# Seven of the sixteen w_ff2 blocks are requested from ScalarE's DMA queue instead of SyncE's

## The chip, the cores and the metric

The kernel runs on eight cores of one Trainium2 chip, every core doing one eighth of the sequence and all of them reading the same weights. The metric is the device time in microseconds of the slowest core. A profiled execution gives each core's span, from its first to its last instruction; the reported time of that execution is a little longer than its longest span. The engines of a core are TensorE (PE, with its weight load PEld), VectorE (DVE), ScalarE (ACT), GpSimd (POOL) and SyncE (SP). SP computes nothing here: it issues DMAs.

## What is computed

One layer of a hybrid encoder: a token-mixing part with three branches, then a squared-ReLU MLP, then a last RMSNorm. The change lies in the weights of the MLP's second product:

```python
D_MODEL, SEQ, FFN_HIDDEN = 1024, 512, 4096      # fp32 throughout

def reference(x, mem, w_in, ..., w_out, w_ff1, w_ff2, ...):
    mem_n = rms_norm(mem, mem_norm_g)
    h = rms_norm(x, norm1_g[l])
    proj = h @ w_in[l]
    o_ret, o_pool, o_mem = ...                   # retention, pooling, memory attention
    merged = gate_r * o_ret + gate_p * o_pool + gate_m * o_mem
    x = x + merged @ w_out[l]
    h = rms_norm(x, norm2_g[l])
    x = x + jnp.square(jax.nn.relu(h @ w_ff1[l])) @ w_ff2[l]
    return rms_norm(x, final_norm_g)
```

## The kernel before

**The weight stream.** All weights are laid out in HBM as one stream of 76 blocks of 1 MB each (128 partitions of 8 KB), in the order in which TensorE uses them. They pass through a ring of SBUF slots: ten slots at first, and six more (`JOINING`) as other tiles are done with; from block 44 on the ring has 16 slots, and block n takes the slot of block n - 16 (`BEFORE[n]`). Stages are runs of blocks. The last ones are `out` (blocks 40 to 43), `ff1_0` to `ff1_3` (44 to 59, four each, w_ff1), `ff2` (60 to 71), `ff2_0` (72, 73) and `ff2_1` (74, 75), the last sixteen being w_ff2. Block 75 is asked for in four quarters.

**Who asks for a block.** In the kernel before it is SP alone, in `load_blocks`, in the order of the stream. Ahead of each DMA (line 344; 347 for the last three quarters) SP waits until the slot's old block has been used (line 340, semaphore `block_used`, which TensorE raises behind a block's last matmul). The DMA raises the slot's own semaphore `raw_in`, on which TensorE's first matmul of the block waits.

**Who uses it.** `project` (line 402) does a block as four fp32 matmuls of 512 columns, each recorded as two, so eight rows to a block; the last four blocks go by line 682 in 256 columns, sixteen rows to a block. TensorE's order is fixed in the code. Between the blocks of ff1_1, ff1_2 and ff1_3, behind the second block of each, it transposes the hidden group before (`turn_hidden(g)`, line 413). ScalarE squares that transposed group into `hidT[g]` (`square_hidden(g)`, line 817), which ff2 needs. So `square_hidden(0)` can run once block 49 has been used, `square_hidden(1)` after 53, `square_hidden(2)` after 57, `square_hidden(3)` after 61.

**The end.** When block 75 has been used, a chain of short steps of DVE, PE and ACT (lines 1119 to 833) adds the residual, norms and stores.

Of the kernel before, what the change touches and what calls it, by code (L numbers as in the profile page):

```python
# [57 lines left out]
STAGES, BLOCKS = {}, 0  # L58
# [13 lines left out]
def ring_plan():  # L72

    slot, uses, before = [], [], []
    queue, joined = [(None, j) for j in range(RING)], RING
    times = [0] * SLOTS
    for n in range(BLOCKS):
        if n in JOINING:
            old, j = None, joined
            joined += 1  # L80
        else:
            old, j = queue.pop(0)
        slot.append(j)
        uses.append(times[j])
        before.append(old)
        times[j] += 1
        queue.append((n, j))
    return slot, uses, before


SLOT_OF, USES_OF, BEFORE = ring_plan()

BANK_USES = ([f"xt{t}{c}" for t in range(TT) for c in range(2)] + [f"k{i}" for i in range(HEADS)]
             + ["qm", "gate_r", "qmT"] + [f"mt{t}{c}" for t in range(MT) for c in range(2)] + ["gate_p"]
# [14 lines left out]
def used_count(n):  # L109

    return n + 1 - sum(b <= n for b in KEY_BLOCKS)


def encoder_kernel(nc, x_rot, mem, stream, params, cos_d, sin_d, band_d,
                   grp_d, gain_rows_d, sel_d, out):
    ctx = ExitStack()
    with ctx:
# [6 lines left out]
        def sb(name, width, dtype=FP32, parts=P):  # L124

            offset = -(-top[0] // 32) * 32
            top[0] = offset + 4 * width
            return at(name, offset, width, dtype, parts)
# [17 lines left out]
        def sem(name):  # L146
            return ctx.enter_context(nc.semaphore(name))
# [8 lines left out]
        ring = [sb(f"ring{s}", BLOCK) for s in range(RING)]  # L156
# [106 lines left out]
        raw_in = [sem(f"raw_in{s}") for s in range(SLOTS)]  # L263
# [6 lines left out]
        block_used, keys_done, mem_keys_done = sem("block_used"), sem("keys_done"), sem("mem_keys_done")  # L270
# [29 lines left out]
        def psum(name):  # L300
            return bank[BANK_OF[name][0]]
# [5 lines left out]
        def full(name):  # L307

            stage = BY_BLOCKS.get(name, name)
            if stage in STAGES:  # L310
                first, count = STAGES[stage]
                return block_used, used_count(first + count - 1)
            if name[0] == "k":
                return keys_done, int(name[1]) + 1
            if name[:2] == "mk":
                return mem_keys_done, int(name[2]) + 1
            b = BANK_OF[name][0]
            counted = [u for u in BANK_USES if BANK_OF[u][0] == b and u not in STAGES and u not in BY_BLOCKS
                       and u[0] != "k" and u[:2] != "mk"]
            return bank_full[b], counted.index(name) + 1  # L320
# [7 lines left out]
        @block.sync  # L328
        def _(sp):
            def load_blocks(stage):  # L330
                first, count = STAGES[stage]
                for n in range(first, first + count):

                    old = BEFORE[n]
                    if n in JOINING:
                        sp.wait_ge(*full(JOINING[n]))
                    elif old in KEY_BLOCKS:
                        sp.wait_ge(chunks_split, 4 * (KEY_BLOCKS.index(old) + 1))
                    elif old is not None:
                        sp.wait_ge(block_used, used_count(old))  # L340

                    slot, landed = ring[SLOT_OF[n]], raw_in[SLOT_OF[n]]
                    whole = HALF if n == BLOCKS - 1 else BLOCK
                    sp.dma_start(slot[:, 0:whole], stream[n][:, 0:whole]).then_inc(landed, 16)  # L344
                    for kk in range(1, BLOCK // whole):
                        c = slice(kk * whole, (kk + 1) * whole)
                        sp.dma_start(slot[:, c], stream[n][:, c]).then_inc(tail_in[kk], 16)

            for t in range(TT):
                sp.dma_start(x_nat[:, t, :], x_rot[t * P:(t + 1) * P, :]).then_inc(rows_in[t], 16)  # L350
            load_blocks("k")
            sp.dma_start(cos[0:P // 2, :], cos_d).then_inc(rope_in, 16)
            sp.dma_start(sin[P // 2:P, :], sin_d).then_inc(rope_in, 16)
            load_blocks("qm")
            for t in range(MT):
                sp.dma_start(mem_nat[:, t, :], mem[t * P:(t + 1) * P, :]).then_inc(rows_in[TT + t], 16)
            for dst, src in ((band[0:NEAR, :], band_d), (grp[:, :], grp_d)):
                sp.dma_start(dst, src).then_inc(late_in, 16)
            for stage in list(STAGES)[2:]:
                if stage == "out":  # L360

                    sp.wait_ge(GT_ready, 4)
                    for dst, src in ((gain_rows[:, :], gain_rows_d), (sel[:, :], sel_d)):
                        sp.dma_start(dst, src).then_inc(final_in, 16)
                load_blocks(stage)
            sp.dma_start(out[:, HALF // 2:], y[:, HALF // 2:])._wait_ge(y_ready[1], 1).then_inc(stored[1], 16)
            sp.wait_ge(stored[1], 16)
            sp.wait_ge(stored[0], 16)
# [329 lines left out]
        def _(act):  # L698
# [116 lines left out]

            def square_hidden(g):
                act.activation(hidT[g][:, :], psum(f"hidT{g}")[:, :], ACT.Square)._wait_ge(*full(f"hidT{g}")).then_inc(hidT_ready, 1)  # L817

            square_hidden(0)
            act.activation(gain_f[:, :], psum("gain_f")[:, :], ACT.Copy)._wait_ge(*full("gain_f")).then_inc(gain_set, 1)  # L820
            for g in range(1, FF_GROUPS):
                square_hidden(g)
# [454 lines left out]
```

## Time and profile before

| what | value |
|---|---|
| time, median of 2 runs (lowest to highest) | 267.76 us (266.71 to 268.8) |
| the profiled execution's own time | 268.27 us |
| its longest span (core 6, to which the profile belongs) | 266.5 us |
| spans of the cores | 262.1 to 266.5 us |
| TensorE matmul busy, share of the span | 212.3 us, 80% |
| read from HBM | 83.47 MB, 314 GB/s over the span |
| SP's DMA queue, share of 16 DMA engines | 94.2% |

The profiled execution's time is 1.8 us above its longest span, and 0.5 us above the median. Times in rows are counted from the start of core 6's span. A row of the timeline gives a start, a duration, the instruction and, in brackets, how long the engine had been idle and what ended that.

### The profile page before, as it was taken

The page shows a single profiled execution, that of the slowest core. Times are in us where ns is not written, and L with a number is a line of the kernel's source. Part 1 is how long each engine was busy: PE and PEld are TensorE (multiplying, and loading weights), DVE is VectorE, ACT ScalarE, POOL GpSimd, SP SyncE. Part 2 cuts the span into 40 slices and gives each one's busy share as a digit, 9 for nine tenths or more (in the row PEclk, how much of TensorE's full clock was granted, in tenths as well). Part 3 has the DMA queues.
Part 4 walks back from the last instruction along what each step waited for, and adds up shares of the span by engine and source line. Part 5 has one row for each costly group of instructions (what it writes and reads, how often), then busy time and mean ns, then how long its engine had stood idle before and what let it go on. Part 6 is the DMA issues. An engine that isn't in the chain of part 4 may idle for free.

```text
span 266.5 us, 3141 instructions; the slowest of 8 cores (262.1 to 266.5 us)
## 1 busy us (share of the span) xinstructions
PE 212.3 (80%) x1174; PEld 113.0 (42%) x1174; DVE 74.3 (28%) x150; ACT 58.1 (22%) x97; POOL 12.6 (5%) x23
## 2 busy tenths in 40 slices
PE   0749999998699999999999988566776766655763
PEld 0738874351699333896955232112121212111232
DVE  0576778952344310231620222010101010000112
ACT  2565628750445251101000011000000003000001
POOL 2111007110000000000100000000000000000000
PEclk9989999999799999999999999999999999999999
DMA  5999999999999999999999999999999999999921
GB/s 136 298 307 346 305 344 326 339 320 350 328 325 334 342 330 330 333 332 332 336 333 339 337 336 346 338 337 331 330 337 348 328 347 322 334 343 325 333 118 41
DMA packets 13093, 83.92 MB, mean 315 GB/s; under 512 B 1604, under 2 KB 1942, under 8 KB 3480
## 3 DMA queue, kind: packets, MB, share of 16 engines
q1 hardware_dynamic: 12792, 83.59, 94.2%
q8 instruction: 9, 0.15, 0.2%
q10 hardware_dynamic: 288, 0.15, 0.2%
q14 instruction: 4, 0.03, 0.0%
HBM read 83.47 MB, written 0.26 MB: 314 GB/s over the span
## 4 chain that ended last, share of the span: by engine, by line
DMA 39%; PE 35%; SPq 19%; DVE 3%; issue 1%; ACT 1%; DVEq 0%; ACTq 0%
DMA ring<-in_stream 39%; SPq L344 18%; PE bank L402 9%; PE bank L427 6%; PE bank L431 6%; PE bank L430 6%; PE bank L463 3%; PE bank L522 3%; PE bank L682 1%; PE bank L510 1%; DVE wk_lo L873 1%; ACT wk_hi L726 1%; SPq L350 1%; DVE decay L930 1%; DVE far L928 0%
## 5 line engine op out<-in xcount | busy, mean ns | idle before, releaser
L402 PE MATMUL bank<-ring,h2T 128*64 128x512 f32 x128 | 31.0, 605 | 16.1 <-DMA ring<-in_stream 15.7
L402 PE MATMUL bank<-ring,h_near 128*64 128x512 f32 x160 | 35.4, 595 | 1.0 <-DMA ring<-in_stream 1.0
L402 PE MATMUL bank<-ring,hidT 128*64 128x512 f32 x96 | 23.2, 605 | 13.6 <-DMA ring<-in_stream 13.6
L402 PEld LDWEIGHTS bank<-ring,h2T 128*64 128x64 f32 x128 | 7.8, 136 | 35.7 <-DMA ring<-in_stream 26.6
L402 PEld LDWEIGHTS bank<-ring,h_near 128*64 128x64 f32 x160 | 11.1, 137 | 23.4 <-issue 20.5
L402 PEld LDWEIGHTS bank<-ring,hidT 128*64 128x64 f32 x96 | 5.8, 136 | 30.4 <-DMA ring<-in_stream 23.5
L427 PE MATMUL bank<-hr_hi,wk_hi 128*128 128x512 f32 x32 | 13.2, 414 | 4.1 <-DVE wk_lo L873 4.1
L1100 DVE TENSOR_SCALAR relu<-bank 128x512 f32<-128x512 f32 x4 | 2.8, 691 | 47.1 <-PE bank L402 47.1
L873 DVE SCALAR_TENSOR_TENSOR wk_lo<-ring,params,wk_hi 128x512 fp32r<-128x512 f32 x16 | 11.5, 749 | 15.2 <-ACT wk_hi L726 14.9
L726 ACT ACTIVATE wk_hi<-ring,params 128x512 fp32r<-128x512 f32 x16 | 11.1, 719 | 18.8 <-PE bank L431 9.4
L431 PE MATMUL bank<-hr_hi,wk_lo 128*128 128x512 f32 x32 | 13.2, 412 | 0.0
L430 PE MATMUL bank<-hr_lo,wk_hi 128*128 128x512 f32 x32 | 13.1, 409 | 0.0
L817 ACT ACTIVATE hidT<-bank 128x512 f32<-128x512 f32 x4 | 2.4, 597 | 48.0 <-PE bank L413 48.0
L476 PE MATMUL bank<-ident,x_nat 128*128 128x128 f32 x32 | 5.7, 352 | 8.1 <-DMA x_nat<-in_x_rot 8.1
L427 PE MATMUL bank<-mr_hi,wk_hi 128*128 128x256 f32 x32 | 9.9, 310 | 2.6 <-DVE wk_lo L873 2.6
L1116 DVE SCALAR_TENSOR_TENSOR x<-bank,inv_ms,x 128x512 f32<-128x512 f32 x1 | 0.7, 749 | 36.7 <-PE bank L402 36.7
L430 PE MATMUL bank<-mr_lo,wk_hi 128*128 128x256 f32 x32 | 9.7, 304 | 0.0
L431 PE MATMUL bank<-mr_hi,wk_lo 128*128 128x256 f32 x32 | 9.7, 303 | 0.0
L682 PE MATMUL bank<-ring,hidT 128*64 128x256 f32 x64 | 7.6, 384 | 2.5 <-DMA ring<-in_stream 2.5
L427 PE MATMUL bank<-wk_hi,hr_hi 128*128 128x256 f32 x32 | 9.2, 286 | 0.0
L430 PE MATMUL bank<-wk_lo,hr_hi 128*128 128x256 f32 x32 | 9.1, 283 | 0.0
L431 PE MATMUL bank<-wk_hi,hr_lo 128*128 128x256 f32 x32 | 9.1, 283 | 0.0
(183 smaller groups left out, 297.7 us busy)
## 6 DMA issues: line engine op xcount, KB each, us to landing
ring<-in_stream SPq DMA_DIRECT2D x75, 1024.0 KB, 30.6
x_nat<-in_x_rot SPq DMA_DIRECT2D x4, 512.0 KB, 8.2
mem_nat<-in_mem SPq DMA_DIRECT2D x2, 512.0 KB, 27.2
ring<-in_stream SPq DMA_DIRECT2D x4, 256.0 KB, 26.0
grp<-in_grp SPq DMA_DIRECT2D x1, 256.0 KB, 25.8
cos<-in_cos_table SPq DMA_DIRECT2D x1, 128.0 KB, 14.0
sin<-in_sin_table SPq DMA_DIRECT2D x1, 128.0 KB, 15.1
out<-y SPq DMA_DIRECT2D x1, 128.0 KB, 1.8
```

What stands on the lines that cost most here:

```text
L344: sp.dma_start(slot[:, 0:whole], stream[n][:, 0:whole]).then_inc(landed, 16)
L402: last = pe.matmul(dst[half * TOK:(half + 1) * TOK, :], lhs(k), w[:, c:c + HALF], start=k == 0, stop=k == 2 * count - 1)
L427: ins = pe.matmul(dst, wh, xh, start=first, stop=False)
L430: pe.matmul(dst, wh, xl, start=False, stop=False)
L431: return pe.matmul(dst, wl, xh, start=False, stop=last)
L463: last = pe.matmul(psum(uses[i])[half * TOK:(half + 1) * TOK, 0:width], lhs(k, head), w[:, c:c + width], start=k == 0, stop=k == KD - 1)
L476: last = pe.transpose(psum(name)[:, j * P:(j + 1) * P], rows[:, t, f:f + P], ident[:, :])
L522: last = pe.matmul(psum("pool")[0:NEAR, :], hN[:, k, :], w[:, kk * S:(kk + 1) * S], start=k == 0, stop=k == KD - 1)
L682: last = pe.matmul(psum(name)[half * TOK:(half + 1) * TOK, 0:width], hidden((FF_GROUPS - 1) * KD + j), w[:, c:c + width], start=j == 0, st ...
L726: act.activation(wk_hi[:, (q % CHUNKS) * S:(q % CHUNKS + 1) * S], ring[SLOT_OF[n]][:, (q % 4) * S:(q % 4 + 1) * S], ACT.Copy, scale=gain[: ...
L873: dve.scalar_tensor_tensor(out=wk_lo[:, c], in0=ring[SLOT_OF[n]][:, (q % 4) * S:(q % 4 + 1) * S], scalar=gain[:, k:k + 1], in1=r32(wk_hi[: ...
L1100: dve.tensor_scalar(relu[g % 2][:, :], psum(name)[:, :], 0.0, None, ALU.max).then_inc(relu_set, 1)
```

## The change

Blocks 61, 63, 65 (`BY_ACT[0]`), 67, 69 (`BY_ACT[1]`) and 71, 73 (`BY_ACT[2]`) are left out of SP's order. ScalarE asks for them, each after the same wait on `block_used` that SP would have made, directly behind `square_hidden(0)`, `(1)` and `(2)`. The slots, TensorE's order and the numbers of bytes are the same. Line numbers move by 5 to 9 (line 344 becomes 350, line 817 becomes 823; the new DMA is line 826).

```diff
+FF2 = STAGES["ff2"][0]
+BY_ACT = {0: (FF2 + 1, FF2 + 3, FF2 + 5), 1: (FF2 + 7, FF2 + 9), 2: (FF2 + 11, FF2 + 13), 3: ()}
...
             def load_blocks(stage):
                 first, count = STAGES[stage]
                 for n in range(first, first + count):
-
+                    if any(n in taken for taken in BY_ACT.values()):
+                        continue
                     old = BEFORE[n]
...
             def square_hidden(g):
                 act.activation(hidT[g][:, :], psum(f"hidT{g}")[:, :], ACT.Square)._wait_ge(*full(f"hidT{g}")).then_inc(hidT_ready, 1)
+                for n in BY_ACT[g]:
+                    act.wait_ge(block_used, used_count(BEFORE[n]))
+                    act.dma_start(ring[SLOT_OF[n]][:, :], stream[n]).then_inc(raw_in[SLOT_OF[n]], 16)
```

SP's last stretch before, from block 60 (slot 10, `ring10_60`; the second number is only part of a tile's name) to block 70 (slot 12):

```order
L344 DMA ring10_60<-in_stream 128x2048
L344 DMA ring11_62<-in_stream 128x2048
L344 DMA ring8_51<-in_stream 128x2048
L344 DMA ring9_52<-in_stream 128x2048
L344 DMA ring0_43<-in_stream 128x2048
L344 DMA ring1_44<-in_stream 128x2048
L344 DMA ring2_45<-in_stream 128x2048
L344 DMA ring3_46<-in_stream 128x2048
L344 DMA ring4_47<-in_stream 128x2048
L344 DMA ring5_48<-in_stream 128x2048
L344 DMA ring12_65<-in_stream 128x2048
```

The same stretch of SP now, from block 60 to the first quarter of block 75 (slot 7):

```order
L350 DMA ring10_60<-in_stream 128x2048
L350 DMA ring8_51<-in_stream 128x2048
L350 DMA ring0_43<-in_stream 128x2048
L350 DMA ring2_45<-in_stream 128x2048
L350 DMA ring4_47<-in_stream 128x2048
L350 DMA ring12_65<-in_stream 128x2048
L350 DMA ring14_67<-in_stream 128x2048
L350 DMA ring6_49<-in_stream 128x2048
L350 DMA ring7_50<-in_stream 128x512
```

Behind block 60 SP asks for 62, 64, 66, 68, 70, 72, 74 and 75. ScalarE's instructions in the MLP before:

```order
L817 ACTIVATE hidT0_71<-bank2 128x512
L820 ACTIVATE gain_f_82<-bank3 128x512
L817 ACTIVATE hidT1_72<-bank5 128x512
L817 ACTIVATE hidT2_73<-bank7 128x512
L817 ACTIVATE hidT3_74<-bank1 128x512
L823 ACTIVATE warm_root_153<-eps_f_152 128x2
```

And now, with blocks 61, 63, 65, then 67, 69, then 71, 73 (slots 11, 9, 1, then 3, 5, then 13, 15):

```order
L823 ACTIVATE hidT0_71<-bank2 128x512
L826 DMA ring11_62<-in_stream 128x2048
L826 DMA ring9_52<-in_stream 128x2048
L826 DMA ring1_44<-in_stream 128x2048
L829 ACTIVATE gain_f_82<-bank3 128x512
L823 ACTIVATE hidT1_72<-bank5 128x512
L826 DMA ring3_46<-in_stream 128x2048
L826 DMA ring5_48<-in_stream 128x2048
L823 ACTIVATE hidT2_73<-bank7 128x512
L826 DMA ring13_66<-in_stream 128x2048
L826 DMA ring15_68<-in_stream 128x2048
L823 ACTIVATE hidT3_74<-bank1 128x512
```

The seven DMAs moved from one queue to the other; nothing else changed its place.

## Rows read from the trace of the kernel before

**Rows 1.** The page: engines, DMA in 40 slices, SP's queue, the chain.

```profile
PE 212.3 (80%) x1174; PEld 113.0 (42%) x1174; DVE 74.3 (28%) x150; ACT 58.1 (22%) x97; POOL 12.6 (5%) x23
...
DMA  5999999999999999999999999999999999999921
GB/s 136 298 307 346 305 344 326 339 320 350 328 325 334 342 330 330 333 332 332 336 333 339 337 336 346 338 337 331 330 337 348 328 347 322 334 343 325 333 118 41
...
q1 hardware_dynamic: 12792, 83.59, 94.2%
...
DMA 39%; PE 35%; SPq 19%; DVE 3%; issue 1%; ACT 1%; DVEq 0%; ACTq 0%
```

**Rows 2.** Stretches: length, busy us of each engine, PEclk, DMA share, GB/s.

```profile
67.00:72.00 5.00, 2.93 (x13) 2.93 (x14) 2.08 (x3) 2.52 (x4) 0.00 (x0) 0.71 0.97 323
...
200.00:240.00 40.00, 25.71 (x112) 6.83 (x108) 1.38 (x2) 2.68 (x4) 0.00 (x0) 1.00 1.00 337
```

**Rows 3.** PE in order of time: blocks 50, 53, 57, a transpose, 63, 65 to 70, 74 with 75.

```profile
183.35 1.94 PE L402 MATMUL bank<-ring,h2T 128*64 128x512 f32 x8 [0.84 <-DMA ring<-in_stream]
...
193.25 1.94 PE L402 MATMUL bank<-ring,h2T 128*64 128x512 f32 x8 [2.02 <-DMA ring<-in_stream]
...
205.83 1.94 PE L402 MATMUL bank<-ring,h2T 128*64 128x512 f32 x8 [1.73 <-DMA ring<-in_stream]
207.69 0.66 PE L413 MATMUL bank<-ident,relu 128*128 128x128 f32 x4
...
225.01 1.94 PE L402 MATMUL bank<-ring,hidT 128*64 128x512 f32 x8 [1.87 <-DMA ring<-in_stream]
...
230.54 1.94 PE L402 MATMUL bank<-ring,hidT 128*64 128x512 f32 x8 [0.80 <-DMA ring<-in_stream]
234.21 1.94 PE L402 MATMUL bank<-ring,hidT 128*64 128x512 f32 x8 [1.73 <-DMA ring<-in_stream]
236.93 1.94 PE L402 MATMUL bank<-ring,hidT 128*64 128x512 f32 x8 [0.78 <-DMA ring<-in_stream]
239.98 1.94 PE L402 MATMUL bank<-ring,hidT 128*64 128x512 f32 x8 [1.11 <-DMA ring<-in_stream]
243.54 1.94 PE L402 MATMUL bank<-ring,hidT 128*64 128x512 f32 x8 [1.62 <-DMA ring<-in_stream]
247.19 1.94 PE L402 MATMUL bank<-ring,hidT 128*64 128x512 f32 x8 [1.72 <-DMA ring<-in_stream]
...
257.99 3.67 PE L682 MATMUL bank<-ring,hidT 128*64 128x256 f32 x32 [0.57 <-DMA ring<-in_stream]
```

**Rows 4.** The ring's DMA issues from 130 us on, and in the first 6 us: ns min/median/max.

```profile
L344 SPq DMA_DIRECT2D ring<-in_stream x33: 562/2561/8017, 127.7 to 229.5; - x33
...
L344 SPq DMA_DIRECT2D ring<-in_stream x2: 672/690/707, 3.3 to 4.0; - x2
```

**Rows 5.** The chain in order of time: SP's issue of block 74 to its landing.

```profile
221.42 36.53 DMA ring<-in_stream
```

**Rows 6.** ScalarE in order of time: the first square, and its own small load `params` at the start.

```profile
182.55 0.60 ACT L817 ACTIVATE hidT<-bank 128x512 f32<-128x512 f32 x1 [18.23 <-PE bank L413]
...
1.08 0.40 ACTq L699 DMA_DIRECT2D params<-in_params  x1
```

**Rows 7.** DMA queues from 2 to 8 us: packets, MB, share of 16 engines.

```profile
q1 hardware_dynamic: 331, 1.24, 81.4%
q10 hardware_dynamic: 144, 0.02, 2.3%
```

**Rows 8.** PE running without waits, and around its longest wait for the stream.

```profile
41.78 13.95 PE L402 MATMUL bank<-ring,h_near 128*64 128x512 f32 x64
...
64.55 1.94 PE L402 MATMUL bank<-ring,h_near 128*64 128x512 f32 x8 [0.38 <-DMA ring<-in_stream]
69.07 0.58 PE L427 MATMUL bank<-mr_hi,wk_hi 128*128 128x256 f32 x1 [2.58 <-DVE wk_lo L873]
...
72.22 0.40 PE L431 MATMUL bank<-mr_hi,wk_lo 128*128 128x256 f32 x1
```

## The prediction, made before the changed kernel ran

> **What bounds the kernel now.** I read the page first. The matmul row says 80% busy, but the row of DMA stands at 9 tenths or more from the second slice to the third last, and SP's queue q1 takes 94.2% of all 16 DMA engines' time [rows 1]. The chain of waits is 39% DMA and 19% SP's issuing, 35% PE [rows 1]. So this is a kernel bound by its weight stream; the question is whether PE ever falls behind it. In the MLP it does not: from 200 to 240 us the DMA share is 1.00 at 337 GB/s while PE is busy 25.71 of 40 us [rows 2]. PE's timeline shows the same block by block: each block's eight matmuls take 1.94 us, and ahead of nearly every one PE was idle 0.8 to 2.0 us for the stream [rows 3]. From block 50 at 183.35 to block 74 at 257.99 there are 24 blocks in 74.6 us, 3.11 us each. I call the start of block k in these rows **slot k**: the moment by which the stream has delivered k blocks. Slots 63 and 65 to 70 stand in [rows 3].
>
> At the end 74 and 75 arrive almost together: PE does both in one run of 3.67 us from 257.99 without a wait [rows 3]. Its end is 261.66, and the span ends 4.8 us later.
>
> **SP's own issuing.** Its DMA issues take 2.56 us at the median and up to 8.02 us late in the program, but 0.69 us in the first 6 us, when its queue is empty [rows 4]. SP is held by a full queue: block 74 is issued from 221.42 on and lands 36.53 us later [rows 5], and 36.5 / 3.11 is eleven to twelve blocks in flight, though the ring has slots for sixteen. An issuer that saves issuing time saves nothing; the queue never runs dry.
>
> **The change, part by part.**
> (a) *SP loses seven issues.* They cost no time now, as the queue is full, so nothing is gained. SP reaches 74 and 75 earlier, and may then wait for 58 and 59 to be used, but with 59, 60, 62, 64, 66, 68, 70 and 72 queued, some 25 us of work. Cost 0.
> (b) *ScalarE gains seven waits and issues.* The waits are met on arrival: 65 needs block 49, 69 needs 53, 73 needs 57, and those are used before the transposes that the squares wait for. An issue costs between 0.69 us (empty queue) and 8.02 us (full queue) [rows 4]; ScalarE's queue is empty, so I take 0.7, 2.1 us for three. Behind them stand the copy of gain_f and the next square, whose inputs come 12 us and more later. Even at 8.02 us each the three last 24 us, and hidT0 itself is made before them. Cost 0, except that at 8 us each the blocks arrive later, which the rivals take up.
> (c) *The order of arrival.* This is the term that counts. The seven blocks used to stand at the end of a FIFO of eleven; now they stand at the head of an empty queue. The only place where both queues work in the trace is the start: ScalarE's `params`, issued at 1.08 us [rows 6] beside SP's backlog, has all its 144 packets between 2 and 8 us among 331 of SP's [rows 7]. So q10 does not wait behind q1; a share of somewhere between a third and a half of the packets is what these rows bear out, and I take one to one. The packets of the ring blocks are equal in both queues, so bytes are shared as packets are.
>
> The Trainium skill speaks to the share that the rows leave open (DMA: Bandwidth & Descriptors, section "Queues, rings and completion order"): each DMA engine goes round the queues that have work, a packet of each in turn. By that rule it is a half and the sum is the one below; by a third it would be the first rival's.
>
> The sum of bytes and the rate stay, so delivery k still ends at slot k; only which block it is changes. ScalarE's first square ends at 182.55 + 0.60 = 183.15 [rows 6]; with issue and first bytes the three blocks begin at about 185, slot 50.6. At half rate SP's 51 then comes at slot 51.4, 52 at 53.4, 53 at 55.4, while 61, 63, 65 arrive by 56.6, far too early. Square 1 follows 53 by 1.94 (use), 0.66 (transpose), 0.60 (square) and about 2 us (issue, first bytes), 5.2 us in all; 67 and 69 then share slots 56.9 to 60.9: 54 at 57.1, 55 at 59.1, 56 at 61, 57 at 62. Square 2 and its issues, 5.2 us on, put 71 and 73 from 63.5 to 67.5: 58 at 63, 59 at 64.5, **60 at 66.5**, 62 at 68. After that all is SP's: 64 at 69, 66 at 70, 68 at 71, 70 at 72, 72 at 73, 74 at 74, 75 last. PE is 3 to 7 blocks behind its old place, and that alone costs nothing: the stream is what it waits for. But from slot 66.5 it has 16 blocks to do instead of ten, and every second one is there already.
> (d) *PE catching up.* Free of waits PE does 64 matmul rows, eight blocks, in 13.95 us, 1.74 a block [rows 8], and the last two in 3.67 [rows 3]; I take 1.73 and 0.2 for the end of the pipe. Two blocks, 3.46 us, now use up one slot of 3.11 us, so PE is the bound from here on. 60 comes at about 235.6 (between 234.21 and 236.93), 60 and 61 end at 239.1, a transpose brings 239.7. 62 is there at 239.98: end 243.44; 64 at 243.54: end 247.00; 66 at 247.19 [rows 3]. Then ten blocks without a wait: 247.19 + 17.3 + 0.2 = 264.7, against 261.66 before. **+3.0 us.** With 60 only at slot 67 (236.93) the run is 236.93 + 16 x 1.73 + 0.6 + 0.2 = 265.4, +3.7.
> (e) *PE's clock.* While the queues share, PE gets a block every 6.2 us and idles 4.3 us in each. Before, it was idle 2.58 us at 69.07, and the granted clock was 0.71 over 67 to 72 [rows 2, 8]: matmuls ran at the lower level of 1.2 GHz from 69.07 to past 72.22, where one still takes 0.40 us [rows 8], about 3.2 us, which costs 1.6 us against 2.4 GHz. A wait of 2.02 us among blocks (193.25) cost nothing, as that block still took 1.94 [rows 3]. So I expect 60 and perhaps 61 slow, +1.7 us: 61 and the transpose end at 241.4 instead of 239.7, past the 239.98 of block 62, and then 14 blocks make 241.4 + 24.2 + 0.2 = 265.8. **+4.1 us**; with 60 at 236.93 it is +5.4. Below 59 low clock costs nothing, since 3.5 us a block fits in 6.2.
> The tail is unchanged. Sum: between +3.0 and +5.4, and I take +4.1. On the profiled execution 268.27 + 4.1 = 272.4; it stands 0.5 above the median of 267.76, so I forecast **271.8 us** (+1.5%). A measurement of this kernel tells 2%, 5.4 us, from no change.
>
> **Rivals.**
> *R1, not slower: ScalarE's blocks do not get ahead.* If issues on ScalarE are held as SP's are (up to 8.02 us [rows 4]), or its packets are served well below one to one, 60 comes near its old place and the catching up begins with fewer blocks in hand. Worked out for a share of one packet in three: 60 comes at slot 64.7, 68 at 70.7, 70 at 72, and PE ends at 252.05 + 6 x 1.73 + 0.2 = 262.7, +1.1. Fully in the old order it is 0. So 267.8 to 268.9 on the median. For it: the long issues [rows 4]. Against: the 144 packets [rows 7]. The Trainium skill (DMA: Bandwidth & Descriptors, section "Issuing engines are not separate DMA queues") says that DMAs of both engines run on the same 16 DMA engines and a second issuer only saves issuing time. By that rule alone the change is worth 0, 268.3. Chance 0.2.
> *R2, slower by over 2%: the shared stretch delivers less.* If two queues on one engine lose x% of rate over the 75 us from slot 50 on, the end moves by 0.75 us per percent beyond the forecast; with +4.1 it passes 5.4 us from 1.7% on. At 3% it is +6.4: 274.2 on the median. For it: nothing here shows the two queues with large packets; between 2 and 8 us the rate is low, but that is the start. The late end of (e), +5.4, lies here too. Chance 0.2.
> *R3: the two queues deliver more.* The best slice of the page is 350 GB/s [rows 1] against 337; 2% would give back 1.5 us: +2.6, 270.4. To be faster than before by anything it would need 5.5%, faster by 2% over 12%, which no stretch shows. Chance 0.1, of it 0.03 for faster by 2%.
> *R4: the DMAs stay where they were.* Excluded by the order of instructions.
> The forecast itself has 0.5, of which a fifth above +5.4.
>
> **The numbers.** Faster 0.03, same 0.67, slower 0.30. The range takes in R1 and most of R2: 267.4 to 274.6.
>
> **What would show each step.** (c): q10 carries some 7.3 MB; PE's starts of 51 to 60 come in gaps of 6 us with three, two and two blocks early, block 60 starts near 235; DMA share stays 1.00. (d): from 60 on PE hardly waits, its end is at 264.7 to 267, and the chain of waits ends in some 25 us of PE instead of DMA. (e): a PEclk below 1 between 185 and 240. (b): issues on ScalarE of 0.7 us. The forecast is wrong if block 60 still starts by 217, if the stream ends earlier or later than 258, or if PE waits again after block 66.

## The result and the profile after

| | before | changed |
|---|---|---|
| median | 268.32 us (14 runs, 266.71 to 269.3) | 270.52 us (15 runs, 268.98 to 274.0) |
| profiled execution | 268.27 us, longest span 266.5 us | 270.05 us, longest span 268.3 us |
| cores' spans | 262.1 to 266.5 us | 264.2 to 268.3 us |
| ratio, 95% interval | | 1.0081 (1.0052 to 1.011) |

The changed kernel is slower by 2.2 us. That is clear of the measurement's noise here and below the 2% that counts as a change. In some executions two or more cores of a die show a granted clock of 0.81 to 0.88 from beginning to end: executions in which one die is over 1% longer for it are left out of the ratios, and the median span of the cores above 0.89 stands beside each ratio of the experiments.

The page after, as in [rows 1]: PE, the granted clock, DMA, GB/s, both queues, the chain.

```profile
PE 219.6 (82%) x1174; PEld 116.3 (43%) x1174; DVE 74.3 (28%) x150; ACT 58.2 (22%) x97; POOL 12.5 (5%) x23
...
PEclk9977999999999999999999999999657957997999
DMA  5999999999999999999999999999999999999911
GB/s 128 305 310 349 313 336 336 327 320 336 305 347 322 349 333 349 324 329 335 333 329 332 349 313 358 331 340 338 340 336 340 341 322 336 337 330 340 312 64 39
...
q1 hardware_dynamic: 11784, 76.25, 86.1%
q10 hardware_dynamic: 1296, 7.49, 8.2%
...
PE 39%; DMA 30%; SPq 22%; DVE 3%; another core or an unknown queue 2%; issue 1%; ACT 1%; DVEq 0%; ACTq 0%
```

7.3 MB have moved to q10 and the DMA engines are as full as before, at the same rate. In the chain PE has gone from 35% to 39% and DMA from 39% to 30%. The granted clock has holes from slice 29 on, where before it had none:

```profile
PEclk9989999999799999999999999999999999999999
```

Four stretches, the second as in [rows 2]: the rate has stayed (337 GB/s before, 334 now), the clock has not (1.00 before, 0.82 now, down to 0.53 in the stretches where blocks come 6 us apart).

```profile
183.00:200.00 17.00, 10.35 (x29) 2.79 (x30) 0.69 (x1) 0.60 (x1) 0.00 (x0) 0.72 1.01 340
200.00:240.00 40.00, 25.63 (x91) 7.08 (x89) 1.38 (x2) 3.28 (x5) 0.00 (x0) 0.82 1.00 334
...
190.00:197.00 7.00, 4.06 (x12) 0.91 (x10) 0.00 (x0) 0.00 (x0) 0.00 (x0) 0.53 1.00 334
...
218.00:225.00 7.00, 6.06 (x18) 1.79 (x18) 0.00 (x0) 0.49 (x1) 0.00 (x0) 0.54 1.00 348
```

PE in order of time on core 6, as in [rows 3]: blocks 50 to 57 one by one with the two transposes, then 58 and 59, 60 and 61, a transpose, 62 and 63, 64 to 71, 72 to 75.

```profile
181.00 1.94 PE L408 MATMUL bank<-ring,h2T 128*64 128x512 f32 x8 [0.55 <-DMA ring<-in_stream]
184.18 1.94 PE L408 MATMUL bank<-ring,h2T 128*64 128x512 f32 x8 [1.25 <-DMA ring<-in_stream]
...
189.70 3.08 PE L408 MATMUL bank<-ring,h2T 128*64 128x512 f32 x8 [2.53 <-DMA ring<-in_stream]
195.72 3.68 PE L408 MATMUL bank<-ring,h2T 128*64 128x512 f32 x8 [2.94 <-DMA ring<-in_stream]
199.33 1.12 PE L419 MATMUL bank<-ident,relu 128*128 128x128 f32 x4
203.61 3.33 PE L408 MATMUL bank<-ring,h2T 128*64 128x512 f32 x8 [3.16 <-DMA ring<-in_stream]
208.84 1.94 PE L408 MATMUL bank<-ring,h2T 128*64 128x512 f32 x8 [1.91 <-DMA ring<-in_stream]
215.13 3.68 PE L408 MATMUL bank<-ring,h2T 128*64 128x512 f32 x8 [4.34 <-DMA ring<-in_stream]
219.75 3.68 PE L408 MATMUL bank<-ring,h2T 128*64 128x512 f32 x8 [0.94 <-DMA ring<-in_stream]
223.36 1.12 PE L419 MATMUL bank<-ident,relu 128*128 128x128 f32 x4
224.41 3.68 PE L408 MATMUL bank<-ring,h2T 128*64 128x512 f32 x16
228.68 3.65 PE L408 MATMUL bank<-ring,hidT 128*64 128x512 f32 x16 [0.59 <-DMA ring<-in_stream]
232.26 0.66 PE L419 MATMUL bank<-ident,relu 128*128 128x128 f32 x4
234.79 3.65 PE L408 MATMUL bank<-ring,hidT 128*64 128x512 f32 x16 [1.88 <-DMA ring<-in_stream]
240.88 15.65 PE L408 MATMUL bank<-ring,hidT 128*64 128x512 f32 x64 [2.43 <-DMA ring<-in_stream]
256.36 7.08 PE L688 MATMUL bank<-ring,hidT 128*64 128x256 f32 x64
```

Blocks 52 to 56 come about 6 us apart, not 3. Odd blocks from 61 on are never waited for. The last wait for the stream ends at 240.88, and behind it PE does twelve blocks in one run of 22.6 us to 263.4; before, it waited last at 257.99 and had two blocks left [rows 3]. That run is the new end of the kernel. The chain shows the same, with PE's two last pieces 22.6 us long in place of a DMA:

```profile
240.88 15.65 PE bank L408 x64
256.53 6.93 PE bank L688 x64
```

ScalarE, as in [rows 6], and its DMA issues by the ring's view: 0.33 to 0.59 us each, 11.0 to 23.9 us from issue to landing.

```profile
180.49 0.60 ACT L823 ACTIVATE hidT<-bank 128x512 f32<-128x512 f32 x1 [17.99 <-PE bank L419]
180.54 1.51 ACTq L826 DMA_DIRECT2D ring<-in_stream  x3
...
200.54 1.01 ACTq L826 DMA_DIRECT2D ring<-in_stream  x2
...
224.56 0.90 ACTq L826 DMA_DIRECT2D ring<-in_stream  x2
```

```profile
L826 ACTq DMA_DIRECT2D ring<-in_stream x7: 334/477/587, 180.5 to 225.0; - x7
...
DMA to landing us min/median/max: 11.0/17.1/23.9
```

The queues between 190 and 197 us, while 61, 63 and 65 come, as in [rows 7]:

```profile
q1 hardware_dynamic: 162, 1.20, 53.3%
q10 hardware_dynamic: 159, 1.14, 46.5%
```

ScalarE's first packets come later than its issues: the issue for 71 starts at 224.56, and q10 has no packet between 226 and 228 us and 5 between 228 and 229.

SP waits 52.9 us for used blocks, up to 11.5 us at once, against 32.9 and 6.6 us before: it gets to blocks 74 and 75 early. As the rate shows, its queue has work meanwhile.

```profile
SPq L346 <- PE bank L408: 52.9, 23, 11.5
```

### The profile page after: what moved, and what is told of

It reads as the page before. It is cut to its first block, busy times and chain, and to the rows that moved or that the text cites. A ratio compares the mean times of both kernels' runs of the same rounds, so it can differ in the third digit from the quotient of the medians.

```text
span 268.3 us, 3141 instructions; the slowest of 8 cores (264.2 to 268.3 us)
## 1 busy us (share of the span) xinstructions
PE 219.6 (82%) x1174; PEld 116.3 (43%) x1174; DVE 74.3 (28%) x150; ACT 58.2 (22%) x97; POOL 12.5 (5%) x23
## 3 DMA queue, kind: packets, MB, share of 16 engines
q10 hardware_dynamic: 1296, 7.49, 8.2%
## 4 chain that ended last, share of the span: by engine, by line
PE 39%; DMA 30%; SPq 22%; DVE 3%; another core or an unknown queue 2%; issue 1%; ACT 1%; DVEq 0%; ACTq 0%
DMA ring<-in_stream 30%; SPq L350 21%; PE bank L408 16%; PE bank L433 5%; PE bank L436 5%; PE bank L437 5%; PE bank L688 3%; PE bank L528 3%; PE bank L516 1%; DVE wk_lo L882 1%; ACT wk_hi L732 1%; SPq L356 1%; PE bank L469 1%; DVE decay L939 1%
## 5 line engine op out<-in xcount | busy, mean ns | idle before, releaser
L408 PE MATMUL bank<-ring,h2T 128*64 128x512 f32 x128 | 38.6, 735 | 23.3 <-DMA ring<-in_stream 22.9
L408 PEld LDWEIGHTS bank<-ring,h2T 128*64 128x64 f32 x128 | 9.1, 156 | 48.0 <-DMA ring<-in_stream 35.7
L408 PEld LDWEIGHTS bank<-ring,hidT 128*64 128x64 f32 x96 | 7.0, 145 | 20.2 <-issue 13.3
L882 DVE SCALAR_TENSOR_TENSOR wk_lo<-ring,params,wk_hi 128x512 fp32r<-128x512 f32 x16 | 11.5, 749 | 12.9 <-ACT wk_hi L732 12.6
L732 ACT ACTIVATE wk_hi<-ring,params 128x512 fp32r<-128x512 f32 x16 | 11.1, 719 | 16.6 <-PE bank L437 8.8
L482 PE MATMUL bank<-ident,x_nat 128*128 128x128 f32 x32 | 6.5, 384 | 7.5 <-DMA x_nat<-in_x_rot 7.5
L433 PE MATMUL bank<-mr_hi,wk_hi 128*128 128x256 f32 x32 | 9.2, 286 | 2.3 <-DVE wk_lo L882 2.3
L433 PEld LDWEIGHTS bank<-hr_hi,wk_hi 128*128 128x128 f32 x32 | 6.7, 208 | 6.5 <-DVE wk_lo L882 5.0
L482 PEld LDWEIGHTS bank<-ident,x_nat 128*128 128x128 f32 x32 | 5.6, 204 | 8.1 <-DMA x_nat<-in_x_rot 8.1
L437 PE MATMUL bank<-mr_hi,wk_lo 128*128 128x256 f32 x32 | 9.1, 283 | 0.0
L436 PE MATMUL bank<-mr_lo,wk_hi 128*128 128x256 f32 x32 | 9.1, 283 | 0.0
```

Of the source, the lines that this page charges most:

```text
L408: last = pe.matmul(dst[half * TOK:(half + 1) * TOK, :], lhs(k), w[:, c:c + HALF], start=k == 0, stop=k == 2 * count - 1)
L433: ins = pe.matmul(dst, wh, xh, start=first, stop=False)
L436: pe.matmul(dst, wh, xl, start=False, stop=False)
L437: return pe.matmul(dst, wl, xh, start=False, stop=last)
L482: last = pe.transpose(psum(name)[:, j * P:(j + 1) * P], rows[:, t, f:f + P], ident[:, :])
L732: act.activation(wk_hi[:, (q % CHUNKS) * S:(q % CHUNKS + 1) * S], ring[SLOT_OF[n]][:, (q % 4) * S:(q % 4 + 1) * S], ACT.Copy, scale=gain[: ...
```

## The experiments

Twelve runs of ten kernels, each timed beside the kernel before on the same chip. On these two chips (e5 to e10 on one, e1 to e4, e11 and e12 on the other) the kernel before takes 264.3 to 264.5 us, and the changed kernel was run on both. The two theories: **order** (blocks that come early push back those that are wanted, and TensorE is left with more work behind the stream) and **two queues** (sharing costs delivered rate). The last column is the median span of cores above 0.89 of the clock, less that of before beside it.

| run | what | ratio (95%) | cores, us |
|---|---|---|---|
| e5 | changed | 1.0082 (1.0051 to 1.0112) | +2.0 |
| e10 | changed | 1.0114 (1.0076 to 1.0151) | +1.9 |
| e12 | changed | 1.0098 (1.0065 to 1.0131) | +2.3 |
| e2 | one queue, early order | 1.0207 (1.0179 to 1.0234) | +5.0 |
| e1 | all seven behind square 2 | 1.0121 (1.0092 to 1.015) | +0.8 |
| e3 | only 71, 73 | 1.0073 (1.0048 to 1.0097) | +0.8 |
| e6 | only 61 to 69 | 1.0000 (0.9972 to 1.0028) | -0.1 |
| e7 | changed, half of PE's work in 60 to 70 | 1.0022 (0.9998 to 1.0046) | +0.7 |
| e8 | before, the same half left out | 0.9986 (0.9958 to 1.0014) | -0.2 |
| e4 | changed, zero matmuls in 52 to 59 | 1.0126 (1.0096 to 1.0157) | +2.3 |
| e9 | the same, and in 61, 63 | 1.0144 (1.011 to 1.0177) | +2.7 |
| e11 | changed, a few in 61, 63 alone | 1.0099 (1.007 to 1.0128) | +2.0 |

**e5, the changed kernel beside the controls.** No edit.

> The changed kernel once more, so that it is timed against the same runs of before as the three beside it. Ratio 1.005 to 1.012 as on record; the median span of the cores at full clock 3 to 4 us above that of before.

As expected, but for the cores: +2.0 us where 3 to 4 were expected. Behind the last wait PE had 12 blocks to do in four cores, which took 22.6 and 22.3 us in two (0 and 7) and 21.0 and 21.3 in the others (1 and 3), and 14 or 16 blocks in the other four.

**e2, order without a second queue.**

```diff
 # the kernel before
+EARLY = {"ff1_3": (56, 57, 61, 63, 65, 58, 67, 69, 59), "ff2": (71, 73, 60, 62, 64, 66, 68, 70),
+         "ff2_0": (72,), "ff2_1": (74, 75)}
...
-                for n in range(first, first + count):
+                for n in EARLY.get(stage, range(first, first + count)):
```

> SP's queue alone, as before, but SP asks in the order in which the changed kernel's blocks arrived: 56, 57, 61, 63, 65, 58, 67, 69, 59, 71, 73, 60, 62, 64, 66, 68, 70, 72, 74, 75. Theory of order: slower than before by as much as the changed kernel or more, ratio 1.006 to 1.018, as block 60 comes only at the place of block 67 and 16 blocks are left for TensorE. Theory of two queues: no change, ratio 1.000, since only one queue is used.

2.07% slower with one queue. PE of its slowest core, from blocks 58 and 59 on:

```profile
212.10 3.68 PE L405 MATMUL bank<-ring,h2T 128*64 128x512 f32 x8 [10.15 <-DMA ring<-in_stream]
221.38 3.68 PE L405 MATMUL bank<-ring,h2T 128*64 128x512 f32 x8 [5.60 <-DMA ring<-in_stream]
231.17 6.14 PE L405 MATMUL bank<-ring,hidT 128*64 128x512 f32 x16 [6.11 <-DMA ring<-in_stream]
...
237.83 17.39 PE L405 MATMUL bank<-ring,hidT 128*64 128x512 f32 x80
255.04 7.08 PE L685 MATMUL bank<-ring,hidT 128*64 128x256 f32 x64
```

After 231.17 PE waits for nothing: all sixteen blocks in 31.0 us. So a second queue is not needed for a loss: order alone makes one, and a larger one than I had put down (1.006 to 1.018). It is not the changed kernel's own order, as the expectation has it. There 61, 63 and 65, asked for from 180.54 us on and landed within 23.9 us of their issue, are in before block 55 is used, and on core 6 block 60 starts at 228.68, when 71 and 73, issued from 224.56 on and never landed in under 11.0 us, are still to come. In e2 block 60 stands behind all seven, so that 16 blocks are left behind it; and 60 and 61 run at the lower clock, 6.14 us instead of 3.65. The 2.07% are therefore not a measure of what order costs the changed kernel.

**e1, two queues, nearly in order.**

```diff
-BY_ACT = {0: (FF2 + 1, FF2 + 3, FF2 + 5), 1: (FF2 + 7, FF2 + 9), 2: (FF2 + 11, FF2 + 13), 3: ()}
+BY_ACT = {0: (), 1: (), 2: tuple(FF2 + j for j in (1, 3, 5, 7, 9, 11, 13)), 3: ()}
```

> All seven odd blocks are still ScalarE's, but it asks for all of them only behind square_hidden(2), when block 57 has been used. Both queues then share from about block 59 on, and the order of arrival is nearly that of use (60, 61, 62, 63, ...). Theory of order (what costs time is that the seven blocks arrive too early, which leaves TensorE 12 to 16 blocks to do behind the stream's pace): back to the time before, ratio 0.997 to 1.004, PE waits for the stream up to the last blocks, PEclk 1.00. Theory of two queues (sharing itself costs delivered rate): slower than before as the changed kernel is, ratio about 1.008, GB/s below 330 while both queues work.

By its time this missed: 1.0121 lies far outside the 0.997 to 1.004 of the theory of order. The cores at full clock are only 0.8 us above before, where those of the changed kernel are 2.3 us above on the same chip (e12), although both queues share for some 45 us. From 205 to 250 us core 2 got 334 GB/s, so "below 330" is refuted:

```profile
205.00:250.00 45.00, 29.04 (x116) 8.19 (x112) 1.44 (x2) 2.08 (x3) 0.00 (x0) 0.92 1.00 334
```

Its PE still gets the blocks by twos and waits in between, up to four blocks before the end:

```profile
237.78 5.30 PE L408 MATMUL bank<-ring,hidT 128*64 128x512 f32 x16 [2.54 <-DMA ring<-in_stream]
243.78 3.65 PE L408 MATMUL bank<-ring,hidT 128*64 128x512 f32 x16 [0.69 <-DMA ring<-in_stream]
249.96 7.13 PE L688 MATMUL bank<-ring,hidT 128*64 128x256 f32 x64 [2.52 <-DMA ring<-in_stream]
```

The time is set by the cores with the low clock, 8 of 32 here: one of them is the slowest core of every execution, and their median span is 265.3 us, where in the kernel before such cores take 261.4. The slowest core at full clock takes 262.6 to 263.6 us, as against 261.9 to 263.1 for the slowest core of before. So e1 speaks for order by its cores at full clock only; why the others lose more here than in the changed kernel (263.4 us in e12) stays open.

**e3 and e6, the two parts of the change alone.** `BY_ACT = {0: (), 1: (), 2: (FF2 + 11, FF2 + 13), 3: ()}` and `{0: (FF2 + 1, FF2 + 3, FF2 + 5), 1: (FF2 + 7, FF2 + 9), 2: (), 3: ()}`.

> Only blocks 71 and 73 are ScalarE's, asked for behind square_hidden(2). Theory of order with the last pair as the culprit (71 and 73 share the queue just when 60, 62 and 64 are wanted): PE then runs at the stream's pace to block 70 and has one block more than before in hand at the end, +0.8 us, ratio 1.000 to 1.005. If instead any block on a second queue costs the same, two sevenths of the change: ratio 1.002; if the sharing behind block 59 is the whole cost, ratio 1.008.

> Blocks 61, 63, 65, 67 and 69 are ScalarE's; 71 and 73 stay with SP. These five arrive as early as in the changed kernel, but nothing shares the queue behind block 57. Theory of the backlog at the end (what counts is how many blocks TensorE has to do in the last part of the stream): SP's 60 and later blocks come at full pace, TensorE's surplus is worked off by block 70, median span within 1 us of before, ratio 0.999 to 1.004. Rival (each early block costs alike, by the clock or by the second queue): five sevenths of the change, +2.3 us, ratio 1.006 to 1.009.

Five of the seven blocks, with the clock holes and the 6 us gaps, cost nothing: ratio 1.0000. The other two cost 0.73% alone, against 0.98% for all seven on the same chip (e12); that is more than the 0.5% I had allowed and far above two sevenths. By the median core it is 0.8 us, as expected, of 2.3: the slowest core lost more than the middle one. PE at the end of e6, where it catches up by block 71 and waits again for 72, 73 and 74:

```profile
230.01 17.39 PE L408 MATMUL bank<-ring,hidT 128*64 128x512 f32 x80
247.79 1.95 PE L688 MATMUL bank<-ring,hidT 128*64 128x256 f32 x16 [0.39 <-DMA ring<-in_stream]
250.50 1.95 PE L688 MATMUL bank<-ring,hidT 128*64 128x256 f32 x16 [0.76 <-DMA ring<-in_stream]
253.04 3.67 PE L688 MATMUL bank<-ring,hidT 128*64 128x256 f32 x32 [0.59 <-DMA ring<-in_stream]
```

and of e3, which keeps the stream's pace until it is given 70 and finds 71 there too, six blocks from the end:

```profile
246.72 1.94 PE L408 MATMUL bank<-ring,hidT 128*64 128x512 f32 x8 [0.84 <-DMA ring<-in_stream]
249.39 3.65 PE L408 MATMUL bank<-ring,hidT 128*64 128x512 f32 x16 [0.73 <-DMA ring<-in_stream]
252.87 7.08 PE L688 MATMUL bank<-ring,hidT 128*64 128x256 f32 x64
```

In all eight cores of e6 PE's last wait is for block 74 or so and its last run 3.7 to 4.4 us, as before; in e3 it is 10.6 us in six cores, 11.1 and 14.0 in the two others. The rival that each early block costs alike (1.006 to 1.009 for e6) is refuted.

**e7 and e8, less work for TensorE.** In `project`, for both kernels:

```diff
                     for kk in range(2):
+                        if kk and 60 <= n < 71:
+                            continue
```

> The changed kernel without the second half of the products of blocks 60 to 70 (the sum of ff2 leaves them out; every block is still loaded and waited for). TensorE then needs 0.9 instead of 1.73 us for each of these eleven. Theory of the backlog: TensorE no longer falls behind the stream, the time returns to that of before, ratio 0.995 to 1.003, and PE waits for the stream up to block 72 or later. Rival (the two queues deliver less or later): still 1.005 or more, with PE waiting at the end.

> The kernel before with the same half products left out, as the control: it is bound by the stream there, so no change, ratio 0.998 to 1.002, by every theory. If it is faster, TensorE was part of the bound before, and the difference of the two half kernels counts.

With half of TensorE's work in 60 to 70 left out (the sum of ff2 lacks it) the changed kernel loses 0.22%, barely to be told from nothing, and PE waits for the stream again near the end; the same cut leaves the kernel before where it was. Nothing was changed in the DMAs, so this is the direct evidence that most of the lost time is TensorE's backlog. What is left, 0.0036 between the two, lies at the edge of both intervals; by the median core it is 0.9 us of the 2.0. The backlog is not quite gone either: four cores of e7 have two blocks to do behind their last wait, as before, but four have 4 to 5.5. Whether that is all of the rest was not tried.

```profile
247.71 2.79 PE L410 MATMUL bank<-ring,hidT 128*64 128x512 f32 x12 [1.46 <-DMA ring<-in_stream]
250.51 3.67 PE L690 MATMUL bank<-ring,hidT 128*64 128x256 f32 x32
254.94 3.67 PE L690 MATMUL bank<-ring,hidT 128*64 128x256 f32 x32 [0.76 <-DMA ring<-in_stream]
```

**e4, e9 and e11, the clock.** Matmuls with zero weights, added to the same sum in `project`. VectorE sets the weights (`scores`) to zero, and PE waits for that once ahead of `ff1_2`:

```diff
+                        for half in range(2 * (kk == 0 and 52 <= n < 60)):    # e9: or n in (61, 63); e11: n in (61, 63)
+                            for again in range(2):                            # e11: range(1)
+                                pe.matmul(dst[half * TOK:(half + 1) * TOK, :], scores[:, 0:TOK],
+                                          w[:, again * HALF:(again + 1) * HALF], start=False, stop=False)
```

> The changed kernel, with four more matmuls of zero weights (64 columns of weights, 512 columns of data) added to each of the blocks 52 to 59, in TensorE's idle time there; the sums stay the same. Theory of the clock (1.5 us of the cost is the granted clock of 0.76 when the last run of 12 blocks begins at 240.88 us): PEclk stays near 1.00 from 190 to 246, the last run takes 21.0 us instead of 22.5, ratio to before about 1.003. Rival (the clock falls anyway in the waits of 1.9 and 2.4 us ahead of blocks 62 and 64, which get no extra work, or the clock does not matter because of another bound): ratio about 1.008 as in the changed kernel. If the added 8 x 0.86 us of work delay TensorE, it is slower than the changed kernel.

> The changed kernel with the zero matmuls of the earlier clock experiment (blocks 52 to 59) and the same four on blocks 61 and 63 too, so that the waits ahead of 62 and 64 come behind more work. There, half of the cores still had a granted clock below full in their last run of 12 blocks (22.6 us against 20.9). Theory: with these the last run is 20.9 us in nearly every core and the ratio falls below that of the changed kernel beside it by up to 0.004. Rival: the fall of the clock costs only the cores that have it, other cores set the time, and the ratio stays that of the changed kernel (within 0.002). A backlog from the added work would show as no wait ahead of block 64 and a later end.

> The changed kernel again, beside the clock experiment on the same chip: ratio 1.005 to 1.012, last runs of 12 blocks or more at the end of every core, 20.9 us where the clock is full and up to 22.6 where it is not.

> The changed kernel with only two zero matmuls (four rows, 0.86 us) on each of the blocks 61 and 63, and none elsewhere: the first two clock experiments had added 1.73 us a block, twice what was meant, and the second made TensorE itself the bound from 213 us on. The added 0.86 us fit in the waits of 1.7 to 2.4 us ahead of 62 and 64. Theory: the wait ahead of 64 shrinks to about 1.5 us, the clock is kept in the last run (20.9 us in nearly all cores), ratio lower than that of the changed kernel beside it by 0.001 to 0.004. Rival: the fall of the clock depends on the long waits of blocks 51 to 60 and comes anyway in some cores, or other cores set the time: no difference beyond the interval.

> The changed kernel, beside the last clock experiment on one chip: ratio 1.005 to 1.012; some cores with a last run of 22 us or more instead of 20.9.

None of the three made the kernel faster. I had sized the filler wrongly: four such matmuls are eight rows and 1.94 us (1.73 in a run), not 0.86:

```profile
214.03 1.94 PE L414 MATMUL bank<-ring,scores 128*64 128x512 f32 x8
```

In e4 the clock was higher, and yet the waits ahead of 64 stayed (1.6 to 2.6 us in seven cores) and three cores had the last run at 22.6 us (not half of them, as the expectation of e9 says). In e9 the clock of the slowest core was full from 220 us on, but TensorE had too much to do: in the eight cores its last wait is at 207 to 214 us and it works 43 to 49 us without one. The ratio is 1.0144 against 1.0114 for the changed kernel beside it (e10, where the last runs are of 12 or 14 blocks, those of 12 at 20.9 us in five cores and 22.4 in one). In e11, sized as meant, the last runs of 12 blocks are 20.9 to 21.1 us in the four cores that keep a high clock throughout; but so they are in the changed kernel beside it (20.9 to 21.0 us in the four cores that end with such a run; I had expected 22 and more in some), and the ratios are equal, 1.0099 and 1.0098. So what the clock adds to the *time* stays open: no filler took it away cleanly. What it costs a core that has the hole in its last run is read directly, inside one execution: 20.9 or 21.0 us for the twelve blocks in six cores of the profiled changed kernel and 22.6 in core 6, its slowest. Core 7 has such a hole too, in a last run of 14 blocks: 26.2 us, where 14 at 1.74 us are 24.4.

## Why the prediction held, and where its steps did not

The forecast was +4.1 us, 271.8 us, with a range of 267.4 to 274.6; measured are 270.52 us and +2.2, so the forecast change is nearly twice the measured one. That the two times stand only 1.3 us apart is in part luck: over 14 runs the kernel before is at 268.32 us, 0.6 above the 267.76 from which the forecast set out.

*(a) and (b), issuing.* Right. The stream's rate stayed and ScalarE's issues took 0.33 to 0.59 us (0.7 assumed). SP waits longer for used blocks, and its queue never runs dry. One reading was off and cost nothing: the input of the copy of gain_f comes 6 us behind the first square, not 12 (ScalarE was idle 6.1 us ahead of it, at 187.21).

*(c), the order of arrival.* Right in kind: 51, 52 and 53 start at 184.18, 189.70 and 195.72, and the share between the queues is near one to one (159 packets to 162 from 190 to 197 us). What the Trainium skill says of the DMA engines going round their queues packet by packet (DMA: Bandwidth & Descriptors, section "Queues, rings and completion order") agrees with that. What the Trainium skill says of issuing engines (DMA: Bandwidth & Descriptors, section "Issuing engines are not separate DMA queues") agrees for the bytes: the rate of both queues together is that of one, 334 GB/s against 337. The time that R1 drew from it, no change, did not come, because the order of arrival changed.
The sizes were off. Block 60 was to come at about 235.6; with block 50 at 181.00 instead of 183.35, that is 233.3. It came at 228.68. Two steps lie behind it. One is "Below 59 low clock costs nothing": on core 6 block 57 took 3.68 us instead of 1.94 and the transpose 1.12 instead of 0.66, so `square_hidden(2)` ran at 224.51, 2.2 us later for it, and 71 and 73 were asked for that much later. The other is "about 2 us (issue, first bytes)": ScalarE's packets for 71 came more than 3.4 us behind the start of its issue. On core 4, where 57 and the transpose ran at full clock, they came some 4 us behind it, and block 60 still started 48.9 us behind block 50, not 52.3. SP had the whole rate until the packets came, and 59 and 60 came ahead. The half rate fell on 62 and 64 instead, which came at 234.79 and 240.88.

*(d), the catching up.* Right, and the cause of most of the loss: e7 against e8 shows it. On core 6 the free run starts at block 64, not 66, 12 blocks instead of 10, at 1.74 us a block as taken (13.95 + 7.08 less overlap, 20.9 us in the cores at full clock).

*(e), the clock.* It fell in the shared stretch as foreseen, but what it costs was put in the wrong place. On four of the eight cores (0, 1, 4, 5) blocks 60 and 61 did run slow, as foreseen, and it cost nothing there, since PE still waited for 64 afterwards (0.7 to 2.4 us). Core 4:

```profile
229.33 5.35 PE L408 MATMUL bank<-ring,hidT 128*64 128x512 f32 x16 [3.16 <-DMA ring<-in_stream]
```

On core 6 block 60 ran at full clock (3.65 us for two); its hole lies behind 240.88 and costs 22.6 - 20.9 = 1.7 us, the size forecast for the slow blocks, in another place. Core 7's hole does not show in its time from block 50 to PE's end, 80.4 us.

*The sum.* On core 6, from the start of block 50 to PE's end, it was 261.66 - 183.35 = 78.3 us before and is 263.4 - 181.0 = 82.4 now: +4.1. That is the forecast's value by luck, as the parts of (c), (d) and (e) had moved against each other. But the time rose by 2.2, and the cores at full clock by 1.9 to 2.3 in e5, e10 and e12. **The term that was mis-sized is (d) with (e), taken from one core for all.** In the profiled executions the eight cores need 78.1 to 80.5 us for this stretch before (mean 79.1) and 79.4 to 82.4 after (mean 80.7), +1.6. Core 6 was one of the quickest before, so 0.8 of the forecast rise comes from having counted from that core; and where the clock is full in the last run, PE's end comes 80.5 us behind block 50 (mean of cores 0 to 5) instead of the forecast 81.3, another 0.8. Together they turn the +3.0 for a full clock into +1.4. The 1.1 that I added for the clock shows on core 6 alone. That core 6's span rose by only 1.8 and not by 4.1 is the stream ahead of the change: its block 50 started 2.35 us earlier in this execution, and the cores' block 50 lay anywhere from 178.1 to 183.3 us before and from 179.2 to 181.0 after.

*The signs.* None of those named for a wrong forecast came: block 60 starts at 228.68, not by 217, the DMA share falls to 0.11 between 257 and 258 us (0.12 before), and PE waits last for block 64.

*The rivals.* R1 (ScalarE's blocks do not get ahead) is refuted by the trace: the sharing is near one to one, and 52 and 53 come 6 us apart. R2 and R3 (less or more rate) are refuted: 334 to 340 GB/s against 337, and e6 at 1.0000 with two queues. R4 is excluded by q10's 7.49 MB. (R1's sum for a third of the packets, 252.05 + 6 x 1.73 + 0.2, is 262.6, +1.0, not 262.7.)

## What to carry to other kernels

In a kernel bound by one ordered stream, an empty second queue is an overtaking lane: what is asked for on it takes half of the rate from what is wanted now. The bytes arrive in the same total time, so the question to ask is how much work is left on the computing engine when the last block that it must wait for has come: two blocks before, twelve after. Early in the stream such an inversion is paid back by the engine's slack (1.4 us a block here), near the end it is not: the five early blocks alone cost nothing, the two late ones alone 0.73% where all seven cost 0.98%.

## What the runs showed of the hardware

- The two hardware queues share the DMA engines near one to one (159 packets to 162, both carrying blocks with rows of 8 KB), and the sum of their rates is that of one queue (334 to 340 GB/s against 337).
- On an empty queue the first packets came over 3.4 us (core 6) and some 4 us (core 4) behind the start of ScalarE's issue, which itself took under 0.6 us.
- SP's queue held eleven to twelve blocks of 1 MB in flight before (36.5 us from issue to landing at 3.11 us a block), and SP's issues then took 2.56 us at the median and up to 8.02 us; the same issue on an empty queue takes ScalarE 0.33 to 0.59 us.
- With a block every 4.6 to 7.9 us and PE idle 1.9 to 4.3 us ahead of most, the granted clock of the changed kernel's core 6 was 0.53 to 0.76 between 190 and 225 us; in the same stretch of before, with a block every 3.1 us, it was 1.00. A block takes 1.94 us at the upper level, 2.4 GHz, and 3.68 us at the lower, 1.2 GHz.
- Where cores run below 0.89 of the clock throughout, the kernel before hardly feels it (261.4 us against 260.9 for the others), e1 does (265.3 against 261.7), and e2, with the most work behind its last wait, does not (265.7 against 265.9). What makes the difference stays open.
